# Attention head by head, with the recurrent half of the output projection between its chunks

**Trace summary.** How to read it: one execution, slowest core, us unless ns; L and a number is a source line. 1 busy time by engine, 2 the same in 40 slices (tenths; PEclk the granted TensorE clock), 3 DMA queues, 4 the chain that set the end, 5 groups by cost and what they waited for, 6 DMA issues and landing times. The chain is left out here.

```text
span 1626.0 us, 29384 instructions
## 1 busy us (share of the span) xinstructions
PE 1518.9 (93%) x11204; PEld 1210.3 (74%) x11204; DVE 960.7 (59%) x2575; ACT 796.9 (49%) x1112; POOL 497.1 (31%) x636
## 2 busy tenths in 40 slices
PE   6999999999899999999999879999999968999998
PEld 5788888877777777777777656767777746777776
DVE  4323221126676777677667668888888866544432
ACT  4424333235656456555645456666666644432320
POOL 2333323333356645654665500000000002212220
PEclk9999999999999999999999969999999988999999
DMA  8543344446111011110101142000000019865642
GB/s 296 211 156 127 114 148 155 156 181 202 71 54 39 34 40 60 33 41 34 59 34 41 50 160 97 27 27 27 14 27 14 14 60 307 267 214 180 222 155 70
DMA packets 82973, 171.50 MB, mean 105 GB/s; under 512 B 9234, under 2 KB 20242, under 8 KB 82834
## 3 DMA queue, kind: packets, MB, share of 16 engines
q1 hardware_dynamic: 82834, 169.62, 30.5%
HBM read 112.97 MB, written 56.62 MB: 104 GB/s over the span
## 5 line engine op out<-in xcount | busy, mean ns | idle before, releaser
L92 PE MATMUL h_banks<-h_w_hi,h_x_hi 128*128 128x512 f32 x1088 | 435.2, 400 | 20.5 <-DVE h_x_lo L669 13.0
L93 PE MATMUL h_banks<-h_w_lo,h_x_hi 128*128 128x512 f32 x1088 | 425.6, 391 | 0.0
L94 PE MATMUL h_banks<-h_w_hi,h_x_lo 128*128 128x512 f32 x1088 | 425.4, 391 | 0.0
L92 PEld LDWEIGHTS h_banks<-h_w_hi,h_x_hi 128*128 128x128 f32 x1088 | 205.4, 189 | 63.5 <-DVE h_x_lo L669 13.4
L94 PEld LDWEIGHTS h_banks<-h_w_hi,h_x_lo 128*128 128x128 f32 x1088 | 205.1, 189 | 43.8
L93 PEld LDWEIGHTS h_banks<-h_w_lo,h_x_hi 128*128 128x128 f32 x1088 | 205.6, 189 | 39.2
L145 POOL TENSOR_TENSOR h_stage_or_levels<-h_stage_or_levels,h_qk_or_hgrn 128x128 f32<-128x128 f32 x192 | 107.0, 557 | 228.8 <-ACT h_stage_or_levels L605 228.8
L1121 ACT ACTIVATE p_scores<-p_scores,p_nmx 128x256 f32<-128x256 f32 (+15 forms) x128 | 153.1, 1196 | 6.2 <-DVE p_nmx L1172 6.0
L1257 PE MATMUL p_ops<-p_V,p_WT 128*128 128x128 f32 x1088 | 147.7, 281 | 8.7 <-ACT p_WT L1130 8.3
L679 DVE TENSOR_REDUCE h_ss<-h_xs_sq_or_tok 128x8 f32<-128x512 f32 x34 | 21.7, 680 | 210.1 <-ACT h_xs_sq_or_tok L501 210.1
L1257 PEld LDWEIGHTS p_ops<-p_V,p_WT 128*128 128x128 f32 x1088 | 133.5, 194 | 15.8 <-ACT p_WT L1130 14.5
(11 more groups left out here) (220 smaller groups left out, 2688.7 us busy)
## 6 DMA issues: line engine op xcount, KB each, us to landing
h_stage_or_levels<-in_w_in SPq DMA_DIRECT2D x32, 512.0 KB, 6.5
h_xs_sq_or_tok<-in_xT SPq DMA_DIRECT2D x17, 512.0 KB, 5.9
h_qk_or_hgrn<-in_x SPq DMA_DIRECT2D x17, 512.0 KB, 5.9
tmp_xh_s<-h_x_hi SPq DMA_DIRECT2D x17, 512.0 KB, 3.6
tmp_xl_s<-h_x_lo SPq DMA_DIRECT2D x17, 512.0 KB, 4.7
h_x_hi<-tmp_xh_s SPq DMA_DIRECT2D x17, 512.0 KB, 3.7
h_x_lo<-tmp_xl_s SPq DMA_DIRECT2D x17, 512.0 KB, 4.6
f_xt<-in_x SPq DMA_DIRECT2D x16, 512.0 KB, 4.8
```

What stands on the lines that cost most here:

```text
L92: eng.matmul(out, x_hi[:, k, :], w_hi[:, k, :], start=(k == 0), stop=False)
L93: eng.matmul(out, x_hi[:, k, :], w_lo[:, k, :], start=False, stop=False)
L94: mm = eng.matmul(out, x_lo[:, k, :], w_hi[:, k, :], start=False, stop=(k == KD - 1))
```

**Timings so far.**

- median of 3 runs: 1627.85 us (1625.07 to 1629.95)
- span of the profiled execution: 1626.0 us
- matrix engine (PE) busy: 1518.9 us, 93%
- vector engine (DVE) busy: 960.7 us, 59%
- scalar engine (ACT) busy: 796.9 us, 49%
- GpSimd (POOL) busy: 497.1 us, 31%
- DMA: 171.50 MB, mean 105 GB/s

**Task.**

```python
def _diff_attend(q, k, v, q_pos, k_pos, lam):
    s = jnp.einsum('bqhmd,bshmd->bhmqs', q, k) * (A_DQK ** -0.5)      # two maps m per head
    s = jnp.where(k_pos[None, :] <= q_pos[:, None], s, -jnp.inf)
    p = jax.nn.softmax(s, axis=-1)
    w = p[:, :, 0] - lam * p[:, :, 1]
    return jnp.einsum('bhqs,bshd->bqhd', w, v)

def _merge(x, o_attn, ag, o_hgrn, hg, subln_g, hgrn_norm_g, lam_init, w_out):
    a = (_rms_norm(o_attn, subln_g) * (1.0 - lam_init)).reshape(B, T, D_ATTN) * jax.nn.silu(ag)
    r = _rms_norm(o_hgrn, hgrn_norm_g).reshape(B, T, D_HGRN) * jax.nn.silu(hg)
    mix = jnp.concatenate([a, r], axis=-1)
    return x + mix @ w_out
```

**Change tried.** Attention goes head by head: the 16 tiles upward for heads 0 and 2 and downward for heads 1 and 3, with the keys and values of two heads resident instead of four. The room holds the recurrent half of w_out, split into hi and lo, which stays resident for the output stage. Between the chunks of attention the matrix engine multiplies r with it, one of 128 units of three products at a time, in one PSUM bank; the scalar engine copies the bank out, GpSimd adds x, and the sum is stored as yr_s. The output stage keeps only the attention half of the product for the prompt tiles, and loads yr_s where it loaded x. The rescaling of a finished row moves from the vector engine (per tile) to the scalar engine (per row).

```diff
-TILES = list(range(1, NP, 2)) + list(range(NP - 2, -1, -2))
+ROWS = [(h, i) for h in range(H) for i in (range(NP) if h % 2 == 0 else range(NP - 1, -1, -1))]
+QUAD = 4 * P
+R_FIRST, R_STEP = 4, 8
...
+        K_hi = [sb(f"K_hi{p}", [P, SEQ], F32R) for p in range(2)]
+        K_lo = [sb(f"K_lo{p}", [P, SEQ], F32R) for p in range(2)]
...
+        R_hi = [sb(f"R_hi{p}", [P, GW], F32R) for p in range(2)]
+        R_lo = [sb(f"R_lo{p}", [P, GW], F32R) for p in range(2)]
...
+        yb = sb("yb", [P, 2, GW])
...
+        ops = ps("ops", [P, 4, DV])
+        yps = ps("yps", [P, GW])
...
+        def slots(n):
+            return max(n_chunks(n), n_chunks(n - 3) + 1)
+
+        def width(n):
+            return (ROWS[n][1] + 1) * P
+
+        last_step = n_rows + 3
+        pe_work, total = [], 0
+        for n in range(last_step):
+            for c in range(slots(n)):
+                if n >= R_FIRST + 2:
+                    total += chunks[n][c][1] if c < n_chunks(n) else 0
+                    total += 2 * chunks[n - 3][c][1] if c < n_chunks(n - 3) else 0
+                pe_work.append(total)
+        n_units = 8 * NP
+        unit_end, at = {}, 0
+        for n in range(last_step):
+            for c in range(slots(n)):
+                unit_end[n, c] = n_units if n >= n_rows - 1 else min(n_units, pe_work[at] * (n_units + 4) // total)
+                at += 1
+
+        def units(n, c):
+            first = unit_end[n, c - 1] if c else unit_end[n - 1, slots(n - 1) - 1] if n else 0
+            return range(first, unit_end[n, c])
+
+        def group_step(g):
+            return next(n for n in range(last_step) for c in range(slots(n)) if 4 * g + 3 in units(n, c))
+
+        y_steps = [group_step(g) for g in range(2 * NP)]
+        raw = [(-1, "k", 0), (-1, "q", 0), (1, "q", 1)]
+        raw += [(4 * c - 2, "k", c) for c in range(1, 4)] + [(4 * c - 1, "k", 4 + c - 1) for c in range(1, 5)]
+        raw += [(4 * w - 3, "q", w) for w in range(2, 4 * H)]
+        raw += [(16 * (h - 1) + 4 * c + 2, "k", 4 * h + c) for h in range(2, H) for c in range(4)]
+        raw += [(R_FIRST + t if t < 2 else y_steps[2 * t - 3] + 1, "r", t) for t in range(NP)]
+        raw.sort()
...
+            def load_v(h, c):
+                if h >= 2:
+                    sp.wait_ge(s["out_ps"], first_wt[16 * (h - 1)])
+                src = io["v_p"][c * QUAD:(c + 1) * QUAD, h * DV:(h + 1) * DV].rearrange("(b p) d -> p b d", p=P)
+                sp.dma_start(V[:, h % 2, 4 * c:4 * c + 4, :], src).then_inc(s[f"v_load{c}"], 16)
...
+            def load_w(k):
+                if k >= 2:
+                    sp.wait_ge(s["w_lo"], k - 1)
+                sp.dma_start(xt[:, k % 2], io["w_out"][(4 + k) * P:(5 + k) * P, :]).then_inc(s["w_load"][k % 2], 16)
+
+            def load_x(t):
+                if t < 2:
+                    sp.wait_ge(s["w_lo"], t + 3)
+                else:
+                    sp.wait_ge(s["y_store"][t % 2], 16 * (t // 2))
+                sp.dma_start(xt[:, t % 2], io["x"][t * P:(t + 1) * P, :]).then_inc(s["x_load"][t % 2], 16)
+
+            def store_y(t):
+                sp.wait_ge(s["y_sum"], 2 * t + 2)
+                sp.dma_start(io["yr_s"][t * P:(t + 1) * P, :], xt[:, t % 2]).then_inc(s["y_store"][t % 2], 16)
...
+            def w_rest(k):
+                pool.wait_ge(s["w_hi"], k + 1)
+                pool.tensor_tensor(wr_lo[:, k, :], xt[:, k % 2], f32(wr_hi[:, k, :]), ALU.subtract).then_inc(s["w_lo"], 1)
+
+            def add_x(t, g):
+                cols = slice(g * GW, (g + 1) * GW)
+                pool.wait_ge(s["x_load"][t % 2], 16 * (t // 2 + 1))
+                pool.wait_ge(s["y_out"], 2 * t + g + 1)
+                pool.tensor_tensor(xt[:, t % 2, cols], xt[:, t % 2, cols], yb[:, g], ALU.add).then_inc(s["y_sum"], 1)
...
+            def out_row(n):
+                act.wait_ge(s["out_ps"], first_wt[n + 1])
+                act.wait_ge(s["recip"], n + 1)
+                if n >= 4:
+                    act.wait_ge(s["store"][n % 4], 16 * (n // 4))
+                act.activation(ob[:, n % 4], ops[:, n % 4, :], ACT.Copy, scale=rl[:, n % 8, 0:1]).then_inc(s["out"], 1)
+
+            def y_rows(g):
+                act.wait_ge(s["y_ps"], g + 1)
+                after(act, s["y_sum"], g - 1)
+                act.activation(yb[:, g % 2], yps[:, :], ACT.Copy).then_inc(s["y_out"], 1)
...
-            def out_rows(u):
-                dve.reciprocal(r0[:, :], ls[:, u % 2, 0, :]).then_inc(s["r0"], 1)
-                dve.wait_ge(s["r0"], u + 1)
-                dve.wait_ge(s["out_ps"], first_wt[H * (u + 1)])
-                if u >= 2:
-                    dve.wait_ge(s["store"][u % 2], 16 * (u // 2))
-                dve.tensor_tensor(ob[:, u % 2].rearrange("p (h v) -> p h v", h=H), ops[u % 2][:, :, :],
-                                  r0[:, :, None].broadcast_to([P, H, DV]), ALU.mult).then_inc(s["out"], 1)
...
                 for q, kk in ((Q_hi, K_hi), (Q_hi, K_lo), (Q_lo, K_hi)):
                     for m in range(2):
                         d = slice(m * DQ, (m + 1) * DQ)
-                        mm = pe.matmul(sps[(k + m) % 4][:, 0:w], q[u % 2][d, h, :], kk[d, h, c0:c0 + w],
+                        mm = pe.matmul(sps[(k + m) % 4][:, 0:w], q[n // 4 % 2][d, at], kk[h % 2][d, c0:c0 + w],
                                        start=(q is Q_hi and kk is K_hi), stop=(q is Q_lo))
                         if q is Q_lo:
                             mm.then_inc(s["sps_full"], 1)
...
+                if c == 0:
+                    after(pe, s["out"], n)
                 for b in range(w // P):
                     kb = c0 // P + b
-                    mm = pe.matmul(ops[u % 2][:, h, :], WT[:, g % 2, b, :], V[:, kb, h * DV:(h + 1) * DV],
-                                   start=(kb == 0), stop=(kb == TILES[u]))
+                    mm = pe.matmul(ops[:, n % 4, :], WT[:, g % 2, b, :], V[:, h % 2, kb, :], start=(kb == 0), stop=(kb == i))
                 mm.then_inc(s["out_ps"], 1)
...
+            def state_rows(u):
+                t, g, k = u // 8, u // 4 % 2, u % 4
+                cols, at = slice(g * GW, (g + 1) * GW), slice(k * P, (k + 1) * P)
+                if k == 0:
+                    pe.wait_ge(s["sps_read"], use_of("r", t) + 1)
+                    after(pe, s["y_out"], u // 4)
+                if u < 4:
+                    pe.wait_ge(s["w_lo"], k + 1)
+                pe.matmul(yps[:, :], R_hi[t % 2][:, at], wr_hi[:, k, cols], start=(k == 0), stop=False)
+                pe.matmul(yps[:, :], R_hi[t % 2][:, at], wr_lo[:, k, cols], start=False, stop=False)
+                mm = pe.matmul(yps[:, :], R_lo[t % 2][:, at], wr_hi[:, k, cols], start=False, stop=(k == 3))
+                if k == 3:
+                    mm.then_inc(s["y_ps"], 1)
+
+            for r in prepared(-1):
                 prep(r)
...
+            for n in range(last_step):
                 n_s, n_v = n_chunks(n), n_chunks(n - 3)
-                if n < n_heads:
-                    for r in prepared(n):
-                        prep(r)
-                for c in range(max(n_s, n_v + 1)):
+                for r in prepared(n):
+                    prep(r)
+                for c in range(slots(n)):
                     if c < n_s:
                         scores(n, c)
                     if c < n_v:
                         weight_columns(n - 3, c)
                     if 1 <= c <= n_v:
                         values(n - 3, c - 1)
-
-
-
+                    for u in units(n, c):
+                        state_rows(u)
...
-        w_hi = sb("w_hi", [P, KD, D], F32R)
-        w_lo = sb("w_lo", [P, KD, D], F32R)
+        w_hi = sb("w_hi", [P, KD // 2, D], F32R)
+        w_lo = sb("w_lo", [P, KD // 2, D], F32R)
...
-                sp.dma_start(xt[0:rows, p], io["x"][i * P:i * P + rows, :]).then_inc(s["x_load"][p], 16)
+                sp.dma_start(xt[0:rows, p], io["yr_s" if i < NP else "x"][i * P:i * P + rows, :]).then_inc(s["x_load"][p], 16)
...
-                if n >= 4:
-                    sp.wait_ge(s["w_lo"], n - 3)
-                sp.dma_start(w_stage[:, n % 4], io["w_out"].rearrange("(k p) n -> p k n", p=P)[:, ks, cols]).then_inc(s["w_load"][n % 4], 16)
+                sp.dma_start(w_stage[:, n], io["w_out"].rearrange("(k p) n -> p k n", p=P)[:, ks, cols]).then_inc(s["w_load"][n], 16)
...
+                    sp.dma_start(mr[0:NS, :], o_rows[0:NS, :]).then_inc(s["mr_load"], 16)
...
                 if i == 0:
-                    pe.wait_ge(s["w_lo"], q + 1)
-                for k in (2 * b, 2 * b + 1):
-                    pe.matmul(yps[g][:, :], hi[:, k, :], w_hi[:, k, cols], start=(k == 0), stop=False)
-                    pe.matmul(yps[g][:, :], hi[:, k, :], w_lo[:, k, cols], start=False, stop=False)
-                    mm = pe.matmul(yps[g][:, :], lo[:, k, :], w_hi[:, k, cols], start=False, stop=(k == KD - 1))
+                    pe.wait_ge(s["w_lo"], q // 2 + 1)
```

(74 more changed lines are left out.)

267 lines of the change are left out of this document (130 added, 137 removed).

**Effect.** Run time went up by 1.6%.

The changed kernel takes 1654.8 us (1653.2 to 1656.2) against 1627.1 us: 1.0159 times as long, with a 95% interval of 1.0138 to 1.018. The prediction was 1615 us, and faster. The ratios leave out two executions in a slower state: one of the kernel before, 3842.9 us, and one with two banks for the keys, 2126.6 us, whose trace is therefore not read.

The account below looks back on a forecast made before the run. The matrix engine was taken to bound both attention and the output stage; idle time in attention -10, opening -7 and -4, thinner quarters +8 sum to -13 us, giving 1615 us, between 1590 and 1638.

Parts of the forecast that it names:

- The matrix engine bounds both stages: Attention among wide rows and output stage: matrix engine busy the whole window, vector engine at 84%, DMA at 0.57.
- What moves cancels between the stages, at 0.18 us a product: 384 of 816 output products and 64 transposes leave the output stage for attention: about 70 us change places.
- Idle time in attention takes 10 us of it: Attention's short rows: four of the shortest at either end instead of eight, recurrent products beside those between heads; 10 us gained.
- The opening gets 11 us shorter, by fewer weights and less time at the low clock: Output stage's opening: four vector splits and 2 MB of loads go, 7 us; products no longer at half clock, 4 us.
- Thinner quarters uncover 8 us: Output stage: halved quarters hide less of samples' softmax steps, key loads and x reload; 8 us lost.
- The strongest way to the other side: Eight samples wait some 3 us each, recurrent bank 32 times 0.5 us: 40 lost against 21 gained, 1647 us; slower 0.22.

**Why the prediction was wrong.**

The main cause: the change takes half of the matrix work out of the output stage's quarters, and that work had covered the steps of the other engines between a sample's or a tile's parts. 95.1 us of products and transposes left the stage and it became 61.2 us shorter (290.8 to 229.6 us); attention, which took them, became 85.7 us longer. With each product of the thinned quarters issued twice, 89.3 us of work more and the same order, loads and samples, the stage became only 49.8 us longer, and its waits behind the opening fell from 24.5 us to about 2 us.

The step of the prediction that failed is its price for the thinned quarters, 8 us; the measured one is 33.9 us. The second is the 11 us that a shorter opening was to give; it gave nothing. By stages: 9.4 us gained in attention, 33.9 us lost in the output stage, 0.6 us ahead of both make the 25.1 us between the two spans.

- *The matrix engine bounds both stages.* Right for the kernel before. For the output stage it stopped being right with the change: the forecast took "busy all the time" as a fact about the stage, when it was a fact about quarters of six products.
- *What moves cancels between the stages, at 0.18 us a product.* The price was off. The products start 0.2325 us apart; 0.18 us came from dividing busy time by 273 instructions, of which only 178 were products of this size. That alone changes nothing in the forecast, where the weight leaves one stage and enters the other. The cancelling failed, since the output stage gave up only 61.2 of the 95.1 us.
- *Idle time in attention takes 10 us of it.* The size held, 9.4 us; the reason given did so only in part, and that is luck. With attention by heads and nothing moved attention took 398.0 us beside 398.2 us, so fewer short rows at the ends are worth nothing. The fill comes from the moved products; with eight tiles moved it was 2.3 us, and with four there was none, for attention grew by 1.7 us more than their weight.
- *The opening gets 11 us shorter, by fewer weights and less time at the low clock.* It got nothing: 11.4 us to the first product before, 11.3 us after, and the first products ran at the lower clock both times. The last thing waited for was the first tile's norm and gates on the vector engine and GpSimd, which ended 8.7 us after the memset both times. That DMA stood at 1.04 and the clock at half was seen, but not who ended the wait.
- *Thinner quarters uncover 8 us.* The mechanism was named and its size was off by four times: 33.9 us. It is made of several parts. Time in which the matrix engine has nothing on record grew by 19.6 us (21.0 to 40.6 us); the other 14.3 us lie in time that is recorded as busy. Of those, 5.1 us are products at the lower clock (starts 0.43 instead of 0.2325 us apart add up to 7.0 us after and 1.9 us before), a cost of waits that the forecast didn't count, and some 3 us are the hidden part of the lag before the transposes of keys, which wait for one PSUM bank (7.1 us more of it than before, 3.9 us of them idle on record). Both figures are sums over the starts in the trace; the remaining 6 us were not split. The granted clock over the stage fell from 0.96 to 0.89.
- *The strongest way to the other side* named samples that wait 3 us each, 24 us, and 16 us for the copy of the single bank in attention, 1647 us. The first was near: the matrix engine waited 15.8 us in steps of the eight samples, 10.4 of them for softmax weights, and paid the lower clock on top. The second was not: that copy was waited for 3.3 us.

One of the waits can be followed to its end. While the matrix engine stood still for 3.50 us, a sample's softmax weights lay transposed and the vector engine had two norms to finish, whose steps alternate with the scalar engine's and one of which had a table reload of 1.28 us in it. From the transposes to the products that need them 5.65 us passed, with 1.4 us of products between them where there had been 2.8 us.

The Trainium skill (TensorE: Matmul & The Clock Gate, "HAM oscillation — how this bites in real kernels") describes a kernel in which the wait for DMA behind each group of products makes the next group start at the lower clock. The trace agrees, with waits for other engines in place of DMA: after a wait of 3.50 us products started 0.43 us apart for 4 us.

Not the cause: attention, which grew by 9.4 us less than the weight of what it took. Late loads neither, in the main. With the gate and x loads of all but the first two tiles left out (11 MB) the stage was 7.1 us shorter of 33.9, and the longest group of new waits stayed at 10.5 us. Not one chain either. A second bank for the keys gave 5.5 us by the medians and 7.5 us by the ratios (1.0113 beside 1.0159), with intervals that overlap; a later sum of the maps and an earlier norm gave nothing in the ratios (1.0157 and 1.0164 beside 1.0159), since removed waits came back as others, and all three together had 1.0143. How much of the loss each chain alone would leave is open. Without any sample step in either kernel the output stage still shrank by 17.4 us less than the weight; but some 7 us of that come from a loop of one tile, 6.73 us long, which doesn't bind where sample steps stand between the quarters (13.4 to 14 us a tile), so the 33.9 us can't be split by it.

How it scales: with the recurrent product of 4, 8 and 16 tiles moved, attention grew by 25.5, 45.3 and 85.9 us over the run with none moved and the output stage shrank by 17.6, 26.5 and 58.9 us. No amount tried was faster than before; four tiles behind the last sample step came nearest, at 1.0026 (1.0008 to 1.0044). Eight tiles have 1.0100 (1.0069 to 1.0131), and within the intervals the loss is in proportion to the tiles moved. Why four already cost something, 1.7 us in attention and 6.2 us in the output stage, was not followed up.

**What to carry to other kernels.**

Work on the busiest engine that stands between the steps of other chains is their cover. Before moving it, take the longest chains of other engines between two such steps and compare them with what will be left between those steps. Two such chains showed here. With no sample steps in the stage, the loop from one tile's transposes over copy, norm and gates to the next tile's takes 6.73 us, and a thinned tile has 5.9 us of matrix work: that binds, where 11.9 us of work hid it. With them, a sample's weights needed 5.65 us from their transposes to the products that use them, against 1.4 us of products in two thinned quarters.

A busy share of 93% or "busy for the whole window" doesn't tell how much of the work is needed to keep it so. Issuing the remaining products twice is a cheap test of it: what the added work doesn't cost is the time that lay open, 39.5 of 89.3 us here.

Moving work between two stages that the same engine bounds can gain only the idle time of the one that receives it, here 9.4 us of 95.1 us moved, and it can lose much more where it leaves.

**What the runs showed of the hardware.**

- The cost of a wait goes on after it. After 3.50 us without work the matrix engine's 512-column products came 0.43 us apart instead of 0.2325 us, for about 4 us, and the 32 short products ahead of them took 1.94 us instead of 1.08 us.
- A wait of 0.16 us per step does not show as idle time of the matrix engine. In front of each group of key transposes the last product's record overlaps the wait; the distance from start to start (0.39 against 0.23 us) and the idle time of the weight load (11.3 us in 17 waits, the two that the matrix engine has on record, 3.9 us, among them) tell of it.
- The scalar engine reloads its table (1.28 us) when the root of a norm and the exponential take turns. It did so seventeen times in the output stage, before as after. One of them stood in the chain behind the wait of 3.50 us.
